# Gate and up products of two latent-only streams as seven block products, with block sums on GpSimd

## The chip, the cores and the metric

The kernel runs on one core of one Trainium2 chip. Its time is device microseconds per execution, and lower is better. The core's engines are named as in the profile: PE (TensorE, with PEld for its weight loads), DVE (VectorE), ACT (ScalarE), POOL (GpSimd) and SP (SyncE, which issues most DMAs).

## The reference, cut to what matters

Two transformer blocks of two layers each work on 512 latent tokens and 256 context tokens of width 1024, in fp32. The first block has attention layers and a chunked RWKV layer, the second a gated linear attention layer and a state-space layer. Each layer ends with a feed-forward part:

```python
def swiglu_2(h, w_in, w_out):
    g, u = jnp.split(h @ w_in, 2, axis=-1)
    return (jax.nn.silu(g) * u) @ w_out
```

with `h` = `rms_norm(x) * (1 + scale) + shift`, `w_in` of 1024 x 5632 (2816 gate columns, 2816 up columns) and `w_out` of 2816 x 1024. The last layer of each block needs no context tokens any more: its output projection and its feed-forward run on the 512 latent tokens alone. These two places are what the change touches.

## The kernel before, in words

**fp32 as three products.** Every fp32 factor is kept as two fp32r halves: hi is the cast value, lo the value minus hi. `three_pass` (L85) issues three PE products for one block, hi x hi (L87), hi x lo (L88) and lo x hi (L89), into one PSUM tile. Activations `h` are kept channel by token, 8 tiles (k) of 128 channels, and stand on the moving side; weights stand still, 128 x 128 at a time.

**The stream.** `stream` (L213) runs a list of phases. A phase has steps, and a step has two weight tiles of 128 columns, j = 0 and 1, each with up to 8 k tiles. SP loads both tiles (512 KB each) into `staged`, ACT casts them to `w_hi` (`split_hi`, L356), DVE subtracts to `w_lo` (`split_lo`, L478), one step ahead of PE; there are two sets of `w`, and one of `staged`. ACT and DVE issue the next step's halves first and then finish this one's results (`finish`). Loops are unrolled by two, so that buffer numbers are constants.

**The two latent-only streams.** `last_of_block` (L3570) makes them, once per block. Their phases: the mixer's output projection (`residual`: 4 steps of two output tiles; in the second block twice, since its input has 16 k tiles in `wide`), then three times a `swiglu` phase (8, 7 and 7 steps) and a `residual` phase that multiplies what it made by rows of `w_out`. In a `swiglu` step tile 0 is the gate and tile 1 the up columns of the same 128 hidden channels. PE makes for each tile 8 k x 3 passes over two column spans, 258 (two of them the shift column) and 256: 96 products per step. DVE scales the gate tile by `rstd` out of PSUM (L520), ACT applies Silu with the shift offset as bias (L415), DVE scales the up tile, forms the product (L549), ACT casts it to `hidden.hi` (L419) and DVE makes `hidden.lo` (L553). The residual phase adds gated results to `xT` (L530).

**Where h comes from.** In the last projection phase (`feeds`), each finished tile of `xT` is squared on ACT (L367), summed on POOL (`squares`, L644) and scaled to `h.hi` on ACT (L374) and `h.lo` on DVE (L491). PE sums the squares across channels after the first gate tile, ACT takes the root, DVE the reciprocal `rstd` (L512), and the gate and up results are scaled afterwards. In the last residual phase (`tally`) squares are summed on POOL (L654) for the next norm. Apart from these sums POOL does nothing in the two streams.

**Elsewhere**, lines that the prediction uses: in the scan of the state-space layer POOL multiplies 512-element tiles (`xr` L3158, `xd` L3162, `dx` L3167) while DVE works on `decay` (L3187, two SBUF operands), `off` (L3226, one operand in PSUM) and `y` (L3235, two SBUF operands). In the RWKV scan POOL multiplies 256-element tiles by masks (L2298).

## Time and profile before

| | us |
|---|---|
| median of 3 runs | 4818.84 |
| lowest, highest | 4803.37, 4821.34 |
| span of the profiled execution | 4821.8 |
| its PE busy | 4076.8 (85%) |
| its DVE busy | 2184.2 (45%) |
| its ACT busy | 1475.2 (31%) |
| its POOL busy | 618.4 (13%) |

The profiled execution is one run of its own. Its span goes from the first to the last instruction, and its start and end lie within a few microseconds of the program's. The mean granted clock of PE over it is 0.909 of full speed. Busy time of an engine includes the time in which an issued instruction is held up by something that is not a semaphore, so a stretched duration is itself a reading. PE's matmuls are pipelined, and their listed durations overlap: distances of their starts are what they cost. The two latent-only streams lie at 2204 to 2612 us and at 4338 to 4807 us of the span.

### The profile page before, as it was taken

What the parts mean: (1) busy time and instruction counts of PE and PEld (TensorE: products, weight loads), DVE (VectorE), ACT (ScalarE), POOL (GpSimd) and SP (SyncE); (2) the same over time, 40 slices, a digit from 0 to 9 for tenths busy, and PEclk for the clock granted to TensorE, in tenths of its full rate; (3) what the DMA queues carried; (4) which work ended last, traced back from release to release, by engine and by line L of the source; (5) the groups of instructions that cost most, each with busy time, mean ns of one, the idle gap of its engine ahead of it and who ended that gap; (6) DMA issues with size and microseconds to landing.
All of it is one profiled execution on the core that took longest, in us unless ns stands there. A gap on an engine that the chain in (4) does not pass through costs nothing. (4 is left out here: it accounts for less than half of the span.)

```text
span 4821.8 us, 85396 instructions
## 1 busy us (share of the span) xinstructions
PE 4076.8 (85%) x36072; PEld 3511.8 (73%) x36072; DVE 2184.2 (45%) x3458; ACT 1475.2 (31%) x2536; POOL 618.4 (13%) x797
## 2 busy tenths in 40 slices
PE   6686799999977757667998875799999995859999
PEld 5554588888964446666998765688888894548998
DVE  4354443334635623235444434543336853854444
ACT  2254321212234322223222333421223334633222
POOL 2010100001101333221000101100001112520000
PEclk8888899999988679888999887899999997869999
DMA  4446322222447742104332326422222344633332
...
DMA packets 677463, 527.33 MB, mean 109 GB/s; under 512 B 124157, under 2 KB 600609, under 8 KB 677120
## 3 DMA queue, kind: packets, MB, share of 16 engines
...
q14 instruction: 77, 0.63, 0.0%
...
## 5 line engine op out<-in xcount | busy, mean ns | idle before, releaser
L87 PE MATMUL acc<-h_hi,w_hi 128*128 128x258 f32 (+2 forms) x4416 | 1394.4, 316 | 46.8 <-DVE w_lo L478 32.6
L89 PE MATMUL acc<-h_hi,w_lo 128*128 128x258 f32 (+2 forms) x4416 | 1390.6, 315 | 0.0
L88 PE MATMUL acc<-h_lo,w_hi 128*128 128x258 f32 (+2 forms) x4416 | 1389.3, 315 | 0.0
L87 PEld LDWEIGHTS acc<-h_hi,w_hi 128*128 128x128 f32 x4416 | 832.6, 189 | 110.0 <-DVE w_lo L478 34.1
L88 PEld LDWEIGHTS acc<-h_lo,w_hi 128*128 128x128 f32 x4416 | 833.3, 189 | 57.8 <-issue 0.5
L89 PEld LDWEIGHTS acc<-h_hi,w_lo 128*128 128x128 f32 x4416 | 832.8, 189 | 56.2
L478 DVE TENSOR_TENSOR w_lo<-staged,w_hi 128x1024 fp32r<-128x1024 f32 (+1 forms) x414 | 486.8, 1215 | 134.8 <-ACT w_hi L356 131.9
L356 ACT CAST w_hi<-staged 128x1024 fp32r<-128x1024 f32 (+1 forms) x414 | 407.2, 1028 | 454.9 <-PE acc L89 362.8
L519 DVE COPY offset<-acc 128x2 f32<-128x2 f32 x276 | 43.7, 158 | 921.8 <-PE acc L89 918.7
L87 PE MATMUL acc<-hidden_hi,w_hi 128*128 128x512 f32 (+1 forms) x1200 | 419.4, 350 | 43.7 <-DVE hidden_lo L613 42.5
L88 PE MATMUL acc<-hidden_lo,w_hi 128*128 128x512 f32 (+1 forms) x1200 | 419.0, 349 | 0.0
L89 PE MATMUL acc<-hidden_hi,w_lo 128*128 128x512 f32 (+1 forms) x1200 | 417.9, 348 | 0.0
L87 PEld LDWEIGHTS acc<-hidden_hi,w_hi 128*128 128x128 f32 x1200 | 228.7, 191 | 73.9 <-issue 43.1
L89 PEld LDWEIGHTS acc<-hidden_hi,w_lo 128*128 128x128 f32 x1200 | 228.4, 190 | 29.3
L88 PEld LDWEIGHTS acc<-hidden_lo,w_hi 128*128 128x128 f32 x1200 | 228.8, 191 | 28.5
L419 ACT CAST hidden_hi<-up 128x768 f32 (+3 forms) x66 | 50.4, 763 | 486.5 <-DVE up L549 486.5
L415 ACT ACTIVATE gate<-gate,offset 128x512 f32<-128x512 f32 (+1 forms) x132 | 81.3, 647 | 319.6 <-DVE gate L520 319.6
L530 DVE SCALAR_TENSOR_TENSOR xT<-acc,modTsecond,xT 128x512 f32<-128x512 f32 x104 | 66.5, 665 | 244.3 <-PE acc L89 244.3
L1325 PE MATMUL probsT_ps<-ident,probs 128*128 128x128 f32 x592 | 107.9, 319 | 69.7 <-DVE probs L1435 58.5
L1325 PEld LDWEIGHTS probsT_ps<-ident,probs 128*128 128x128 f32 x592 | 75.0, 160 | 125.8 <-DVE probs L1435 103.7
L432 ACT ACTIVATE gate<-gate,offset 128x512 f32<-128x512 f32 x104 | 61.6, 631 | 337.4 <-DVE gate L520 337.4
L641 POOL COPY squares<-square 128x768 f32<-128x768 f32 (+1 forms) x8 | 6.2, 772 | 1224.5 <-ACT square L367 1224.5
...
## 6 DMA issues: line engine op xcount, KB each, us to landing
staged<-in_w_ffn_in SPq DMA_DIRECT2D x88, 512.0 KB, 4.5
staged<-in_ffn_w_in SPq DMA_DIRECT2D x88, 512.0 KB, 4.6
...
staged<-in_ssd_w_in SPq DMA_DIRECT2D x42, 512.0 KB, 4.7
rows<-acum SPq DMA_DIRECT2D x40, 512.0 KB, 5.6
...
```

The costliest lines, as they stand in the source:

```text
L87: nc.tensor.matmul(out, w[0], x[0], start=start, stop=False)
L88: nc.tensor.matmul(out, w[0], x[1], start=False, stop=False)
L89: return nc.tensor.matmul(out, w[1], x[0], start=False, stop=stop)
L356: nc.scalar.copy(ws[s].hi[:, 0:p.KT, cols], staged[:, 0:p.KT, cols]).then_inc(S["w_hi"], 1)
L415: op = nc.scalar.activation(gate[s][:, t0:t0 + tn], gate[s][:, t0:t0 + tn], ACT.Silu, bias=offset[s][0][:, b:b + 1])
L419: nc.scalar.copy(hidden.hi[:, bass.ds(i, 1), 0:TOK - lo], up[s][:, wide]).then_inc(S["hidden_hi"], 1)
L432: op = nc.scalar.activation(into, gate[j][:, t0:t0 + tn], ACT.Identity, bias=offset[s][j][:, b:b + 1])
L478: nc.vector.tensor_tensor(ws[s].lo[:, 0:p.KT, cols], staged[:, 0:p.KT, cols], ws[s].hi[:, 0:p.KT, cols].bitcast(F32), ALU.subtract).then_i ...
L519: nc.vector.tensor_copy(offset[s][j][:], a[:, 254:256])
L530: op = nc.vector.scalar_tensor_tensor(out=xt, in0=acc[2 * s + j][:, c0:c0 + tn], scalar=p.gates[:, bass.ds(2 * i + j, 1), b], in1=xt, op0= ...
L641: op = nc.gpsimd.tensor_copy(squares[:, wide], square[j][:, wide])
L1325: tr = nc.tensor.transpose(probsT_ps[:, k * P:(k + 1) * P], probs[n % 2][:, k * P:(k + 1) * P], ident[:])
```

## The change

`last_of_block` no longer calls `stream` but a new function, `lat_stream`, made for latent tokens alone. What it does:

- **Seven block products.** The gate/up product of a step is taken as a 2 x 2 product of blocks. Weights: A11 (gate columns, k 0 to 3), A12 (gate, k 4 to 7), A21 (up, k 0 to 3), A22 (up, k 4 to 7), each 128 x 4 x 128. Activations: B11, B12 (k 0 to 3, low and high 256 tokens), B21, B22 (k 4 to 7). The pieces q = 0 to 6 are A11 B11; (A21+A22)(B12-B11); (A21+A22-A11)(B22-B12+B11); A12 B21; (A21-A11)(B12-B22); (A12-A21-A22+A11) B22; A22 (B21-B22+B12-B11). Each piece is 4 k x 3 passes over 258 columns into a PSUM bank of its own: 84 products per step.
- **Weight sums.** The four sums (q = 1, 2, 4, 5) are made on POOL from the staged fp32 weights (`combine`), 128 x 512 each, for the next step. ACT casts all seven pieces and DVE makes their low parts, each into one buffer that PE has just left.
- **Results.** ACT copies banks 0 and 1 out of PSUM (`kept_m1`, `kept_m5`). DVE adds the other five banks in order, each sum with one operand in PSUM. POOL adds `kept_m5` twice (256 elements, `joined`) and scales the upper half of the up tile (`up_scaled`). DVE scales the gate and the lower half of up, forms the product and hidden's low part.
- **h.** `Sevens` holds seven combined blocks of 4 k x 258 columns. For k below 4 two are made (B11, B12-B11), for the others five at once. The pieces wait for them in the first step (`h_early`, `h_late`).
- **The rest.** `staged` has two buffers; residual steps are as before, with one PSUM bank per tile; the feed-forward phases have 8, 8 and 6 steps. `ssd_readout` writes its result into two tensors, `front` and `hidden`, in place of `wide`, and `front` is given back before `h` is allocated over it.

The core of the diff (blank lines dropped):

```diff
+    with ExitStack() as ctx:
+        sb, ps = memory(nc, ctx)
+        staged = [sb(f"staged{s}", [P, KD, 256]) for s in range(2)]
+        w = Halves(sb, "w", [P, 2 * KD * 256])
...
+        piece = lambda t, q: t[:, q * QUAD * P:(q + 1) * QUAD * P].rearrange("p (k c) -> p k c", k=QUAD)
+        sums = [sb(f"sums{n}", [P, QUAD, P]) for n in range(4)]
...
+        early, shared = sb("early", [P, QUAD, 2, HALF]), sb("shared", [P, 5 * HW])
+        late = shared[:, 0:5 * HALF].rearrange("p (n t) -> p n t", n=5)
+        u2, u3, upper, both = (shared[:, c:c + n] for c, n in ((0, HW), (HW, HW), (2 * HW, HW), (3 * HW, EXTRA + LAT)))
```

SP and PE:

```diff
+                        if then is not None and then.kind == "fast":
+                            sp.wait_ge(S["piece_ready"], n * SEVEN + (SEVEN * then.f0 + SEVEN))
...
+                        sp.dma_start(staged[s][:, 0:p.KT, j * P:(j + 1) * P],
+                                     p.w[:, :, bass.ds(i * p.stride + p.cols[j], P)]).then_inc(w_landed[s][j], 16)
+                for p in phases:
+                    steps_in(sp, p, lambda i, s: load(p, i, s))
...
+                def emptied(p, i, q):
+                    if is_step(i, 0):
+                        if q in (0, 1, 3):
+                            pe.wait_ge(S["res_used"], 2 * p.r0 - {0: 2, 1: 1, 3: 0}[q])
+                    elif q < 2:
+                        pe.wait_ge(S["kept"], 2 * i + (2 * p.f0 - 1 + q))
+                    else:
+                        pe.wait_ge(S["added"], 5 * i + (5 * p.f0 - 6 + q))
+                def fast(p, i, s):
+                    for q in range(SEVEN):
+                        pe.wait_ge(S["piece_ready"], i * SEVEN + (SEVEN * p.f0 + q + 1))
+                        emptied(p, i, q)
...
+                        for k in range(QUAD):
+                            if opening_step(p, i) and q == 0:
+                                pe.wait_ge(S["h_early"], k + 1)
+                            if opening_step(p, i) and q == 2:
+                                pe.wait_ge(S["h_late"], k + 1)
+                            mm = three_pass(nc, bank[q][:, 0:HW], (piece(w.hi, q)[:, k, :], piece(w.lo, q)[:, k, :]),
+                                            (h.hi[:, q, k, :], h.lo[:, q, k, :]), k == 0, k == QUAD - 1)
+                        mm.then_inc(S["piece_done"], 1)
```

ACT:

```diff
+                def split_piece(p, i, s, q):
+                    if is_step(i, 0):
+                        act.wait_ge(S["tile_ready"], 2 * p.r0 - (2 if q < 4 else 0))
+                    else:
+                        act.wait_ge(S["piece_done"], i * SEVEN + (SEVEN * p.f0 - 6 + q))
+                    if q in SUM_FOR:
+                        act.wait_ge(S["sum_ready"], 4 * i + (4 * p.f0 + SUM_FOR[q]))
+                        src = sums[SUM_FOR[q] - 1][:]
+                    else:
+                        landed(act, p, i, s, 1 if q == 6 else 0)
+                        src = raw(s, q)
+                    nc.scalar.copy(piece(w.hi, q), src).then_inc(S["piece_hi"], 1)
...
+                    first = is_step(i, 0) and p.f0 == 0
+                    done(0)
+                    if not first:
+                        act.wait_ge(S["added"], 5 * i + (5 * p.f0 - 3))
+                    nc.scalar.copy(kept_m1[:], bank[0][:, 0:HW]).then_inc(S["kept"], 1)
+                    ahead(0)
+                    done(1)
+                    if not first:
+                        act.wait_ge(S["joined"], 2 * i + 2 * p.f0)
+                    nc.scalar.copy(kept_m5[:], bank[1][:, 0:HW]).then_inc(S["kept"], 1)
+                    ahead(1)
+                    ahead(2)
+                    ahead(3)
...
+                    ahead(4)
+                    ahead(5)
+                    act.wait_ge(S["gate_scaled"], i + (p.f0 + 1))
+                    nc.scalar.activation(gate[:], gate[:], ACT.Silu, bias=both[:, 0:1]).then_inc(S["silu_ready"], 1)
+                    ahead(6)
+                    act.wait_ge(S["product_ready"], i + (p.f0 + 1))
+                    nc.scalar.copy(hidden.hi[:, bass.ds(i, 1), :], up[:]).then_inc(S["hidden_hi"], 1)
```

DVE:

```diff
+                def split_piece(p, i, s, q):
+                    dve.wait_ge(S["piece_hi"], i * SEVEN + (SEVEN * p.f0 + q + 1))
+                    src = sums[SUM_FOR[q] - 1][:] if q in SUM_FOR else raw(s, q)
+                    V.tensor_tensor(piece(w.lo, q), src, piece(w.hi, q).bitcast(F32), ALU.subtract).then_inc(S["piece_ready"], 1)
...
+                        V.tensor_tensor(h.lo[:, 0:2, kt, EXTRA:HW], early[:, kt], h.hi[:, 0:2, kt, EXTRA:HW].bitcast(F32), ALU.subtract
+                                        ).then_inc(S["h_early"], 1)
+                    else:
+                        k = kt - QUAD
+                        V.tensor_tensor(late[:, 0, :], late[:, 3, :], early[:, k, 1, :], ALU.subtract).then_inc(S["t2_made"], 1)
+                        V.scalar_tensor_tensor(out=late[:, 2, :], in0=xT[:, k, high], scalar=factor[:, k:k + 1], in1=late[:, 3, :],
+                                               op0=ALU.mult, op1=ALU.subtract)
+                        dve.wait_ge(S["t2_made"], k + 1)
+                        V.tensor_tensor(late[:, 4, :], late[:, 1, :], late[:, 0, :], ALU.subtract).then_inc(S["t_made"], 1)
+                        dve.wait_ge(S["h_hi"], kt + 1)
+                        V.tensor_tensor(h.lo[:, 2:SEVEN, k, EXTRA:HW], late, h.hi[:, 2:SEVEN, k, EXTRA:HW].bitcast(F32), ALU.subtract
...
+                    ahead(0)
+                    ahead(1)
+                    done(2)
+                    dve.wait_ge(S["kept"], 2 * i + (2 * p.f0 + 1))
+                    if not first:
+                        dve.wait_ge(S["joined"], 2 * i + (2 * p.f0 - 1))
+                    V.tensor_tensor(u2, bank[2][:, 0:HW], kept_m1[:], ALU.add).then_inc(S["added"], 1)
+                    ahead(2)
+                    done(3)
+                    if not first:
+                        dve.wait_ge(S["silu_ready"], i + p.f0)
+                    V.tensor_tensor(both[:, 0:HW], bank[3][:, 0:HW], kept_m1[:], ALU.add).then_inc(S["added"], 1)
+                    ahead(3)
+                    if first:
+                        dve.wait_ge(S["std_ready"], 1)
+                        V.reciprocal(rstd[:], square[0][:]).then_inc(S["rstd_ready"], 1)
+                        dve.wait_ge(S["rstd_ready"], 1)
+                    done(4)
+                    if not first:
+                        dve.wait_ge(S["joined"], 2 * i + 2 * p.f0)
+                    dve.wait_ge(S["added"], 5 * i + (5 * p.f0 + 1))
+                    V.tensor_tensor(u3, bank[4][:, 0:HW], u2, ALU.add).then_inc(S["added"], 1)
+                    ahead(4)
+                    done(5)
+                    dve.wait_ge(S["joined"], 2 * i + (2 * p.f0 + 1))
+                    V.tensor_tensor(both[:, HW:], bank[5][:, EXTRA:HW], both[:, HW:], ALU.add).then_inc(S["added"], 1)
+                    dve.wait_ge(S["added"], 5 * i + (5 * p.f0 + 4))
+                    V.tensor_tensor(gate[:], both[:, EXTRA:], rstd[:], ALU.mult).then_inc(S["gate_scaled"], 1)
+                    ahead(5)
+                    done(6)
+                    V.tensor_tensor(upper, bank[6][:, 0:HW], u3, ALU.add).then_inc(S["added"], 1)
+                    dve.wait_ge(S["added"], 5 * i + (5 * p.f0 + 5))
+                    V.tensor_tensor(up[:, 0:HALF], upper[:, EXTRA:HW], rstd[:, 0:HALF], ALU.mult).then_inc(S["pair_used"], 1)
+                    dve.wait_ge(S["up_scaled"], i + (p.f0 + 1))
+                    dve.wait_ge(S["silu_ready"], i + (p.f0 + 1))
+                    dve.wait_ge(S["pair_used"], i + (p.f0 + 1))
+                    V.scalar_tensor_tensor(out=up[:], in0=up[:], scalar=upper[:, 0:1], in1=gate[:], op0=ALU.add, op1=ALU.mult
+                                           ).then_inc(S["product_ready"], 1)
+                    ahead(6)
+                    dve.wait_ge(S["hidden_hi"], i + (p.f0 + 1))
+                    V.tensor_tensor(hidden.lo[:, bass.ds(i, 1), :], up[:], hidden.hi[:, bass.ds(i, 1), :].bitcast(F32), ALU.subtract
```

POOL:

```diff
+                def combine(p, i, s):
+                    def free(q):
+                        if not (is_step(i, 0) and p.f0 == 0):
+                            pool.wait_ge(S["piece_ready"], i * SEVEN + (SEVEN * p.f0 - SEVEN + q + 1))
+                    a11, a12, a22 = (raw(s, q) for q in (0, 3, 6))
+                    a21 = staged[s][:, 0:QUAD, P:2 * P]
+                    landed(pool, p, i, s, 1)
+                    free(1)
+                    G.tensor_tensor(sums[0][:], a21, a22, ALU.add).then_inc(S["sum_ready"], 1)
+                    landed(pool, p, i, s, 0)
+                    pool.wait_ge(S["sum_ready"], 4 * i + (4 * p.f0 + 1))
+                    free(2)
+                    G.tensor_tensor(sums[1][:], sums[0][:], a11, ALU.subtract).then_inc(S["sum_ready"], 1)
+                    free(4)
+                    G.tensor_tensor(sums[2][:], a21, a11, ALU.subtract).then_inc(S["sum_ready"], 1)
+                    pool.wait_ge(S["sum_ready"], 4 * i + (4 * p.f0 + 2))
+                    free(5)
+                    G.tensor_tensor(sums[3][:], a12, sums[1][:], ALU.subtract).then_inc(S["sum_ready"], 1)
...
+                def fast(p, i, s):
+                    then, n = following(p, i)
+                    if then is not None and then.kind == "fast":
+                        combine(then, n, 1 - s)
+                    first = is_step(i, 0) and p.f0 == 0
+                    pool.wait_ge(S["kept"], 2 * i + (2 * p.f0 + 2))
+                    pool.wait_ge(S["added"], 5 * i + (5 * p.f0 + 1))
+                    if not first:
+                        pool.wait_ge(S["gate_scaled"], i + p.f0)
+                    G.tensor_tensor(both[:, HW:], u2[:, EXTRA:HW], kept_m5[:, EXTRA:HW], ALU.add).then_inc(S["joined"], 1)
+                    pool.wait_ge(S["added"], 5 * i + (5 * p.f0 + 3))
+                    if not first:
+                        pool.wait_ge(S["hidden_ready"], i + p.f0)
+                    G.tensor_tensor(up[:, HALF:LAT], u3[:, EXTRA:HW], kept_m5[:, EXTRA:HW], ALU.add).then_inc(S["joined"], 1)
+                    if first:
+                        pool.wait_ge(S["rstd_ready"], 1)
+                    pool.wait_ge(S["joined"], 2 * i + (2 * p.f0 + 2))
+                    G.tensor_tensor(up[:, HALF:LAT], up[:, HALF:LAT], rstd[:, HALF:LAT], ALU.mult).then_inc(S["up_scaled"], 1)
```

The phases:

```diff
-        def last_of_block(modT, gain, w_out, w_ffn, tally, hidden=None):
+        def last_of_block(modT, gain, w_out, w_ffn, tally, parts=None):
             with ExitStack() as inner:
                 sb, _ = memory(nc, inner)
-                h = Halves(sb, "h", [P, KD, ONLY_LAT.width])
-                source = None if hidden else mix
-                hidden = hidden or Halves(sb, "hidden", [P, KD, LAT])
-                phases = out_phases(w_out, hidden, modT, ONLY_LAT, "x_ready" if source is not None else "")
-                phases += ffn_phases(h, hidden, *w_ffn, modT, ONLY_LAT)
+                h = Sevens(sb, "h")
+                mixers = parts or (Halves(sb, "hidden", [P, KD, LAT]),)
+                hidden, source = mixers[-1], None if parts else mix
+                w_in, w_back = w_ffn
+                phases = [LatPhase("residual", rows_of(w_out[n * D:(n + 1) * D, :]), (0, P), 2 * P, 4, x, gates_of(modT, GATE_MIX),
+                                   x_sem="" if parts else "x_ready") for n, x in enumerate(mixers)]
+                phases[-1].feeds = True
+                for f0, n in ((0, 8), (8, 8), (16, 6)):
+                    phases.append(LatPhase("fast", rows_of(w_in), (f0 * P, FF + f0 * P), P, n))
+                    phases.append(LatPhase("residual", rows_of(w_back[f0 * P:(f0 + n) * P, :]), (0, P), 2 * P, 4, hidden, gates_of(modT, GATE_FFN),
+                                           x_sem="hidden_ready", x_base=f0))
                 phases[-1].tally = True
-                stream(nc, xT, ones, ONLY_LAT, h, hidden, phases, [(modT, gain, SHIFT_FFN, SCALE_FFN, False)], source=source, tally=tally)
+                lat_stream(nc, xT, ones, h, hidden, phases, (modT, gain, SHIFT_FFN, SCALE_FFN), tally, source=source)
```

## Rows read from the trace of the kernel before

**Rows 1.** The page, busy time: busy us (share of the span) xinstructions.

```profile
PE 4076.8 (85%) x36072; PEld 3511.8 (73%) x36072; DVE 2184.2 (45%) x3458; ACT 1475.2 (31%) x2536; POOL 618.4 (13%) x797
```

**Rows 2.** Table of stretches: us, busy of each engine (x), PEclk, DMA share, GB/s.

```profile
2244.00:2609.00 365.00, 365.00 (x2617) 344.91 (x2617) 166.22 (x227) 99.91 (x123) 7.09 (x6) 1.00 0.32 93
4416.00:4508.00 92.00, 92.00 (x704) 88.60 (x704) 47.43 (x63) 30.22 (x38) 5.18 (x4) 1.00 0.32 92
```

**Rows 3.** Timeline of PE, one tile of a gate/up step: start us, us, instruction.

```profile
4574.07 0.28 PE L87 MATMUL acc<-h_hi,w_hi 128*128 128x258 f32 x1
...
4576.94 0.28 PE L87 MATMUL acc<-h_hi,w_hi 128*128 128x256 f32 x1
```

**Rows 4.** Timeline of DVE, one gate/up step [idle before it <- releaser].

```profile
4456.65 0.16 DVE L519 COPY offset<-acc 128x2 f32<-128x2 f32 x1 [4.94 <-PE acc L89]
4456.73 0.68 DVE L520 TENSOR_TENSOR up<-acc,rstd 128x512 f32<-128x512 f32 x1
4457.52 0.75 DVE L549 SCALAR_TENSOR_TENSOR up<-up,offset,gate 128x512 f32<-128x512 f32 x1
4458.96 0.69 DVE L553 TENSOR_TENSOR wide_lo<-up,wide_hi 128x512 fp32r<-128x512 f32 x1 [0.69 <-ACT wide_hi L419]
4459.91 2.36 DVE L478 TENSOR_TENSOR w_lo<-staged,w_hi 128x1024 fp32r<-128x1024 f32 x2 [0.26 <-ACT w_hi L356]
...
4468.05 0.16 DVE L519 COPY offset<-acc 128x2 f32<-128x2 f32 x1 [4.94 <-PE acc L89]
```

**Rows 5.** Timeline of DVE, a 256-element instruction that reads PSUM.

```profile
2129.59 0.42 DVE L2208 TENSOR_TENSOR grow<-big,masks 128x256 f32<-128x256 f32 x1 [3.47 <-PE big L2000]
```

**Rows 6.** Groups of instructions, 4416 to 4508: xcount | busy, mean ns | idle before.

```profile
L356 ACT CAST w_hi<-staged 128x1024 fp32r<-128x1024 f32 x16 | 15.9, 1044 | 0.0
...
L374 ACT ACTIVATE h_hi<-xT,factor 128x512 fp32r<-128x512 f32 x4 | 2.8, 708 | 0.0
```

**Rows 7.** Groups of instructions of POOL, whole span, same columns.

```profile
L2298 POOL TENSOR_TENSOR lev<-lt,masks 128x256 f32<-128x256 f32 x120 | 82.7, 730 | 0.0
...
L654 POOL TENSOR_TENSOR tally<-tally,square 128x512 f32<-128x512 f32 x14 | 18.0, 1285 | 49.1 <-ACT square L410 49.1
```

**Rows 8.** Timelines of DVE and POOL while h is made.

```profile
4411.92 0.74 DVE L491 SCALAR_TENSOR_TENSOR h_lo<-xT,factor,h_hi 128x512 fp32r<-128x512 f32 x1
4413.32 1.28 DVE L491 SCALAR_TENSOR_TENSOR h_lo<-xT,factor,h_hi 128x512 fp32r<-128x512 f32 x1 [0.65 <-ACT h_hi L374]
...
4412.75 1.30 POOL L644 TENSOR_TENSOR squares<-squares,square 128x512 f32<-128x512 f32 x1 [4.07 <-ACT square L367]
```

**Rows 9.** Lines 3226, 3235, 3167: ns min/median/max; timelines of DVE and POOL.

```profile
L3226 DVE TENSOR_TENSOR off<-off_ps,by_token x32: 675/678/684, 4074.1 to 4248.1; 128x512 f32<-128x512 f32 x32
...
L3235 DVE TENSOR_TENSOR y<-y,dx x16: 691/764/1566, 4075.6 to 4247.5; 128x512 f32<-128x512 f32 x16
...
L3167 POOL TENSOR_TENSOR dx<-xt,skip x16: 1037/1046/2027, 4066.4 to 4235.5; 128x512 f32<-128x512 f32 x16
...
4137.92 1.49 DVE L3187 TENSOR_TENSOR decay<-decay,cb 128x1024 f32<-128x1024 f32 x1
...
4138.28 2.03 POOL L3167 TENSOR_TENSOR dx<-xt,skip 128x512 f32<-128x512 f32 x1
```

**Rows 10.** Timeline of DVE, the reciprocal of a stream's first gate/up step.

```profile
4440.33 3.35 DVE L512 RECIPROCAL rstd<-square 128x512 f32<-128x512 f32 x1 [1.71 <-ACT square L392]
```

**Rows 11.** The page, DMA issues: KB each, us to landing.

```profile
staged<-in_w_ffn_in SPq DMA_DIRECT2D x88, 512.0 KB, 4.5
```

**Rows 12.** Timeline of PE at the lower clock; table of stretches.

```profile
53.06 0.63 PE L87 MATMUL acc<-h_hi,w_hi 128*128 128x512 f32 x1
53.49 0.63 PE L88 MATMUL acc<-h_lo,w_hi 128*128 128x512 f32 x1
...
1738.00:2118.00 380.00, 266.40 (x10026) 248.49 (x10028) 122.67 (x294) 96.49 (x299) 122.39 (x178) 0.89 0.20 46
4250.00:4337.00 87.00, 38.23 (x224) 37.19 (x224) 36.30 (x40) 27.94 (x20) 18.02 (x4) 0.58 0.41 148
```

308 lines of the change are left out of this document (300 added, 8 removed).

## The prediction

> **What bounds the kernel now.** I read the page's busy shares first: PE is busy 85% of the span and DVE less than half of it [rows 1]. An average over forty stages does not say what one stage is worth, so I next read the table of stretches for the two latent-only streams. In both, PE is busy for the whole stretch at full clock, while DVE is busy 45 to 52% and POOL next to nothing [rows 2]. There every microsecond taken off PE would be a microsecond gained, as long as no other engine takes its place.
>
> Third, the start times of single matmuls. Their listed durations overlap, so I use distances of starts. The 24 products of a 258-column span take 4576.94 - 4574.07 = 2.87 us [rows 3], 0.1196 us each. A gate/up step has 96 products, half of them two columns narrower, and the same DVE instruction comes back every 4468.05 - 4456.65 = 11.40 us [rows 4]: 96 x 0.119, PE's time and nothing else. Two streams have 22 such steps each: 250.8 us per stream, 501.6 us in all, 10% of the span.
>
> **PE's part.** A new step is 7 x 4 x 3 = 84 products of 258 columns: 84 x 0.1196 = 10.05 us, 1.35 us less. Over 44 steps that is 59 us. The residual products keep their number, whether split 8, 7, 7 or 8, 8, 6, and their pace.
>
> **DVE's part.** In the old step DVE makes two low parts of weights (2.36 us for both), scales two accumulators, forms the product and one low part of hidden; it idles 4.94 us before the up tile [rows 4]. The new step, in nominal durations: seven low parts of 512 elements at 0.69 (the row of the same size and kind, hidden's low part) = 4.83; five sums of 256 to 258 elements with one operand in PSUM at 0.42 [rows 5] = 2.10; gate x rstd 0.69; the upper half x rstd 0.42; the product 0.75; hidden's low part 0.69. Sum 9.48 us for 16 instructions. An instruction that does not wait starts about 0.08 us before the previous one ends (4456.73 against 4456.65 + 0.16), one that waits for the previous result about 0.11 after it (4457.52 against 4456.73 + 0.68) [rows 4]. With 12 of the first kind and 3 of the second: 9.48 - 0.96 + 0.33 = 8.85 us. So DVE would use 88% of a 10.05 us step, before anything disturbs it. ACT makes seven casts of half the old size (about 0.6 each by the 1.04 of 1024 elements), two copies out of PSUM, one Silu and one cast, near 6.4 us [rows 6]; it stays covered.
>
> **POOL's part.** It is idle in these steps now. A sum of two full 512-element operands takes 1.29 us, a 256-element one 0.73 [rows 7]. Four block sums, two joins and one scaling: 4 x 1.29 + 3 x 0.73 = 7.35 us, alone well inside the step. **The question is whether DVE and POOL can do this at the same time.** The trace answers it. DVE makes h_lo, with two operands in SBUF, in 0.74 us when POOL rests. The one issued at 4413.32 takes 1.28, and POOL's sum runs from 4412.75 to 4414.05: DVE ends 0.55 us after POOL, which is what 512 elements stream in. It did nothing while POOL ran [rows 8]. The scan stage shows the other direction: POOL's dx, 1.04 us at its median, takes 2.03 at 4138.28, and ends 0.90 us after DVE's decay (4140.31 against 4139.41), which was itself stretched. In that same stage DVE's instruction with one operand in PSUM never goes beyond 0.684 in 32 times, while the one with two in SBUF reaches 1.566 [rows 9]. So the two engines exclude one another whenever DVE reads two SBUF operands.
>
> What one instruction takes from the other: DVE 0.55 us for 512 elements, 0.29 for 256. POOL: 0.90 of 1.04 after its release means 0.14 of start-up outside; so 1.15 of 1.29 and 0.59 of 0.73. Per step POOL holds the path 4 x 1.15 + 3 x 0.59 = 6.37 us, DVE ten 512-element instructions and one of 256, 5.8 us. Together **12.2 us, more than the old 11.40.** That is the floor of a steady step. For the value I walk the order of the code, one DVE instruction between two of POOL. The first join (0.59) runs beside a PSUM sum (0.42 - 0.08) and costs DVE 0.26; the second join 0.3 (beside another); the scaling 0.6; the first block sum 0.8 (beside the sum for `upper`); the other three about 1.1 each. That is 5.26, less 0.06 of start-up hidden each of six times: 4.9. So T = 8.85 + 4.9 = **13.75 us**. Behind a blocked low part stand, in order on DVE, the PSUM sums that empty PE's banks and the next low part, so PE, done in 10.05, waits about a quarter of the time.
>
> The Trainium skill, SBUF — State Buffer, "Who interferes with whom", has the same exclusion but says that the one who starts holds the pair for the whole instruction. By that, with whole durations, a step would be 7.35 + 7.38 = 14.7 us and the sum below about 4949; the rows' 0.55 us remainder speaks for the shorter hold, and I keep the rows' value.
>
> **A phase and a stream.** DVE sets the pace, and PE runs ahead of it by up to six pieces. From the end of the residual tile in front, the last low part of the first step is there after about 3.0 us (residual update 0.75, three low parts). Each further step adds T. After the last one DVE has hidden's low part, four PSUM sums, gate x rstd, the joins in between and the first plain low part (1.2) to do before PE gets residual weights: about 5.5 us. So a phase of n steps lasts (n - 1) T + 8.5; for 8, 8 and 6 steps 19 T + 25.5 = 286.8 us against 250.8: **+36 us per stream**.
>
> **The opening step.** Before, one h tile per residual tile was prepared by one ACT and one DVE instruction. Now each of the last four needs about 0.7 (ACT scale, [rows 6]), three DVE instructions of 0.42, an ACT cast and a DVE subtraction of 1280 elements. Scaled from the rows of 1024 these are 1.3 and 1.5 us: about 5 us in series per tile, with one buffer for all. A residual step's two tiles need 10 us where PE needs 10.9, and DVE has 2.8 us of low parts and the updates besides. I put the last h 12.9 us after the last residual tile. PE covers 2.9 with the first two pieces: a hole of 10 us. The reciprocal of 3.35 us [rows 10] falls partly into it. I take +11 per stream; bounds 5 (the chain half hidden) and 15 (the reciprocal bare and a slow clock after the hole). The few first instructions of a stream, the split of `wide` into `front` and `hidden`, the second staging buffer and the same DMA bytes (4.5 us to land, one step ahead, [rows 11]) I cost at nothing: PE's or DVE's work of a whole step covers a load, and without that cover its 4.5 us would be paid.
>
> **Sum.** 2 x (36 + 11) = +94 us on the profiled span of 4821.8, which is 3 us above the median of the three runs. On the median: **4913 us**, +2%.
>
> **Rivals.**
> 1. *PE's saving arrives.* If POOL's sums fell into DVE's PSUM sums and gaps, T would be PE's 10.05. Phases 22 x 10.05 = 221, so -30 a stream; opening +11 and three junctions of 2 us give it back in part: 2 x -13 = -26, **4793**. For it: DVE alone needs 8.85. Against it: the floor of 12.2 counts such overlap as perfect already. The turning point is a step of 11.3 us: only below it does a stream come out faster. Chance 0.07.
> 2. *Holds shorter than I read.* If they were a twelfth shorter than at the floor and all else hid, T = 11.2: 19 x 11.2 + 25.5 - 250.8 + 11 = -1.5 a stream, **4816**. Anything from 10.7 to 11.9 stays within 0.5% (24 us), about what a measurement of this kernel can tell from no change. Against it stands that the walk above already comes to 1.5 us over the floor. Chance 0.08.
> 3. *The clock falls.* With holes in each step PE could be granted the lower level. At 1.2 GHz 512 columns start 0.43 us apart [rows 12], so 258 take 0.22 and a step 18.5: 22 x 18.5 - 250.8 + 11 = +167 a stream, **5153**. For it: a stretch where PE is busy 44% had a mean grant of 0.58. Against it: one with PE busy 70% kept 0.89 [rows 12], and the new step has 73%. The Trainium skill, TensorE: Matmul & The Clock Gate, "HAM oscillation — how this bites in real kernels", tells of kernels whose PE cools again at each wait; by it alone the time would be the 5153 of this rival. No row here shows a step like the new one. Chance 0.05.
>
> That the change does not do what it says (PE still 96 products) is excluded by its loops.
>
> **How the numbers follow.** The forecast has 0.80. Its ends: T = 12.2 and an opening of 9 give 2 x (6.5 + 9) = +31, 4850; nothing of POOL hidden but 0.34 under each of two PSUM sums, T = 8.85 + 7.35 - 0.7 = 15.5, with opening 15, gives 2 x (69 + 15) = +168, 4987. I take 4850 to 4985; it leaves all three rivals outside, 0.20 together. Faster 0.07, same 0.08, slower 0.85.
>
> **What would show it.** Right: gate/up steps 13 to 14.5 us apart; PE busy near 75% in them, waiting for `w_lo`; DVE's low parts from 0.69 to well over 1.5 us, the PSUM sums still 0.42; POOL's sums up to 1.9; one PE hole near 10 us per stream at the first step, for `h_lo`. Wrong: steps at 10 to 11 us, or low parts all at 0.69, or a grant of 0.5 in the steps.

## The result, and the profile after

The changed kernel takes **4898.03 us** (median of 4 runs, 4892.11 to 4899.25) against 4816.9 for the kernel before (4 runs): ratio 1.0168, 95% interval 1.0151 to 1.0184. The forecast was 4913, with 4850 to 4985. Measured once more, beside experiment 6, the ratio was 1.0167 (1.0147 to 1.0187).

The page of the changed kernel, with its span, its busy shares and its costliest group of the new products:

```profile
span 4895.9 us, 86612 instructions
...
PE 4066.8 (83%) x35544; PEld 3481.3 (71%) x35544; DVE 2526.1 (52%) x3852; ACT 1591.1 (32%) x2860; POOL 1033.7 (21%) x1105
...
L87 PE MATMUL bank<-h_hi,w_hi 128*128 128x258 f32 x1232 | 360.3, 292 | 79.3 <-DVE w_lo L1017 59.8
```

Against [rows 1], PE lost only 10 us of busy time in a span 74 us longer, while DVE gained 342 us and POOL 415. The last line says what PE now waits for: the low part of a weight piece (`w_lo`, made by DVE).

The stretches that answer to [rows 2], and one around the start of the second gate/up phase of the second stream:

```profile
core 0: us, PE busy (x) PEld busy (x) DVE busy (x) ACT busy (x) POOL busy (x), PEclk, DMA share, GB/s
2244.00:2609.00 365.00, 323.29 (x2161) 298.26 (x2161) 304.26 (x375) 141.90 (x254) 200.64 (x148) 0.96 0.29 81
4416.00:4508.00 92.00, 78.49 (x396) 66.35 (x395) 60.42 (x67) 35.93 (x57) 32.07 (x23) 0.93 0.20 58
4602.00:4713.00 111.00, 102.62 (x712) 95.21 (x710) 91.26 (x112) 39.75 (x77) 67.70 (x49) 1.00 0.28 76
```

The third stretch, at 4602, holds 31 us of residual products and then steady steps. In it the clock stays at 1.00, DVE is busy 82% of the time and POOL 61%. Where [rows 2] had PE at 100%, it now has holes. In the two stretches of [rows 2] the granted clock was 1.00 before; now it is 0.96 and 0.93. The account of the prediction below, under the steps put at nothing, tells where it fell.

One steady gate/up step on DVE, from its first PSUM sum (`u2`) to the same of the next step; it answers to [rows 4]:

```profile
start us, us, engine line op out<-in xcount [idle before <-releaser]
4639.02 0.41 DVE L1082 TENSOR_TENSOR shared<-bank,kept_m 128x258 f32<-128x258 f32 x1
4639.36 0.68 DVE L1017 TENSOR_TENSOR w_lo<-sums,w_hi 128x512 fp32r<-128x512 f32 x1
...
4640.30 0.89 DVE L1017 TENSOR_TENSOR w_lo<-staged,w_hi 128x512 fp32r<-128x512 f32 x1
...
4643.10 1.23 DVE L1017 TENSOR_TENSOR w_lo<-sums,w_hi 128x512 fp32r<-128x512 f32 x1
4644.25 0.41 DVE L1106 TENSOR_TENSOR shared<-bank,shared 128x258 f32<-128x258 f32 x1
4644.70 1.06 DVE L1108 TENSOR_TENSOR up<-shared,rstd 128x256 f32<-128x256 f32 x1
4645.90 1.56 DVE L1112 SCALAR_TENSOR_TENSOR up<-up,shared,gate 128x512 f32<-128x512 f32 x1
4647.38 1.79 DVE L1017 TENSOR_TENSOR w_lo<-staged,w_hi 128x512 fp32r<-128x512 f32 x1
4649.10 1.78 DVE L1116 TENSOR_TENSOR hidden_lo<-up,hidden_hi 128x512 fp32r<-128x512 f32 x1
...
4652.01 0.41 DVE L1082 TENSOR_TENSOR shared<-bank,kept_m 128x258 f32<-128x258 f32 x1
```

and POOL in the same step:

```profile
4639.57 1.06 POOL L1203 TENSOR_TENSOR shared<-shared,kept_m 128x256 f32<-128x256 f32 x1 [1.62 <-issue]
4641.60 1.03 POOL L1207 TENSOR_TENSOR up<-shared,kept_m 128x256 f32<-128x256 f32 x1 [0.97 <-DVE shared L1097]
4642.71 1.07 POOL L1211 TENSOR_TENSOR up<-up,rstd 128x256 f32<-128x256 f32 x1
4643.75 1.73 POOL L1155 TENSOR_TENSOR sums<-staged 128x512 f32<-128x512 f32 x1
4645.61 1.30 POOL L1159 TENSOR_TENSOR sums<-sums,staged 128x512 f32<-128x512 f32 x1
4646.87 1.75 POOL L1161 TENSOR_TENSOR sums<-staged 128x512 f32<-128x512 f32 x1
4648.59 1.74 POOL L1164 TENSOR_TENSOR sums<-staged,sums 128x512 f32<-128x512 f32 x1
```

The reader is to see three things. The step lasts 4652.01 - 4639.02 = **12.99 us**, and DVE has no idle time in it, in the lines left out either. The sums with an operand in PSUM all last 0.41, while low parts of one and the same size last 0.68, 0.89, 1.23 and 1.79. And the two engines take turns: POOL's third sum ends at 4648.62, DVE's low part beside it 0.55 later (4649.17); POOL's fourth sum ends at 4650.33, 1.16 after that; DVE's hidden_lo ends 0.55 later again (4650.88). These are the two holds of the prediction, 0.55 and 1.15 ([rows 7], [rows 8] and [rows 9]), now in a chain.

What PE waited for in that phase, the second (4633 to 4731):

```profile
engine line waited for: us in total, times, longest us
PE bank L87 <- DVE w_lo L1017: 9.3, 9, 1.7
...
```

The opening of the second stream, on DVE: the update of the last two projection tiles, the combined blocks of `h` made from them, and the low parts of weights behind those:

```profile
4474.97 1.40 DVE L1049 SCALAR_TENSOR_TENSOR xT<-bank,modTsecond,xT 128x512 f32<-128x512 f32 x2
...
4482.42 0.43 DVE L1030 TENSOR_TENSOR shared<-shared,early 128x256 f32<-128x256 f32 x1 [0.85 <-ACT shared L918]
...
4483.16 1.48 DVE L1034 TENSOR_TENSOR shared<-shared 128x256 f32<-128x256 f32 x1
4485.97 2.56 DVE L1036 TENSOR_TENSOR h_lo<-shared,h_hi 128x1280 fp32r<-128x1280 f32 x1 [1.32 <-ACT h_hi L928]
...
4489.65 3.44 DVE L1017 TENSOR_TENSOR w_lo<-staged,w_hi 128x512 fp32r<-128x512 f32 x2
```

and PE's waits from 4430 to 4510:

```profile
PE bank L87 <- DVE h_lo L1036: 9.7, 2, 6.3
PE bank L87 <- DVE w_lo L1017: 3.8, 3, 2.3
...
```

PE left the last projection tile at 4470.0. DVE updated the last two tiles only at 4474.97, because low parts slowed by POOL stood ahead of them, then took 5.9 us for each tile's h in series (the lines of the first of the two are left out). The last `h_lo` was there at 4488.5, 18.6 us after PE's last residual product, and DVE was through these lines at 4493.1, 23 us after it, before its first PSUM sum.

**Where the time went.** From the starts of PE's products, in the second stream (us; a phase is counted from the end of the work in front of it to the start of the work behind it):

| | before | after | difference | predicted |
|---|---|---|---|---|
| projection, 16 tiles | 88.8 | 92.6 | +3.8 | 0 |
| first gate/up phase (8 steps) | 91.9 | 117.3 | +25.4 | +23.9 |
| second (7, now 8 steps) | 79.4 | 96.2 | +16.8 | +25.3 |
| third (7, now 6 steps) | 79.4 | 70.0 | -9.4 | -2.2 |
| three residual phases | 120.2 | 124.9 | +4.6 | 0 |
| stream | | | +41.2 | +47 |

The column "predicted" is (n - 1) x 13.75 + 8.5 for each phase, with 11 more in the first, less the time before. The first stream came to +37.9 (417.9 before, 455.8 after). Together that is +79 in the two profiled executions, whose spans differ by 74. The rest of the kernel, where nothing was changed, took between 3924 and 3944 us in the ten traces of this case, so 5 us there say nothing.

### The profile page after: what moved, and what is told of

The parts are those of the page before. It is cut to its first block and busy times, and to the rows that moved or that the text cites. A ratio compares the mean times of both kernels' runs of the same rounds, so it can differ in the third digit from the quotient of the medians.

```text
span 4895.9 us, 86612 instructions
## 1 busy us (share of the span) xinstructions
PE 4066.8 (83%) x35544; PEld 3481.3 (71%) x35544; DVE 2526.1 (52%) x3852; ACT 1591.1 (32%) x2860; POOL 1033.7 (21%) x1105
## 5 line engine op out<-in xcount | busy, mean ns | idle before, releaser
L87 PE MATMUL acc<-h_hi,w_hi 128*128 128x512 f32 (+1 forms) x3008 | 997.0, 331 | 46.2 <-DVE w_lo L478 34.2
L89 PE MATMUL acc<-h_hi,w_lo 128*128 128x512 f32 (+1 forms) x3008 | 994.9, 331 | 0.0
L88 PE MATMUL acc<-h_lo,w_hi 128*128 128x512 f32 (+1 forms) x3008 | 993.0, 330 | 0.0
L87 PEld LDWEIGHTS acc<-h_hi,w_hi 128*128 128x128 f32 x3008 | 566.9, 188 | 108.9 <-DVE w_lo L478 35.3
L88 PEld LDWEIGHTS acc<-h_lo,w_hi 128*128 128x128 f32 x3008 | 568.0, 189 | 57.0
L89 PEld LDWEIGHTS acc<-h_hi,w_lo 128*128 128x128 f32 x3008 | 567.4, 189 | 56.1
L87 PE MATMUL bank<-h_hi,w_hi 128*128 128x258 f32 x1232 | 360.3, 292 | 79.3 <-DVE w_lo L1017 59.8
L89 PE MATMUL bank<-h_hi,w_lo 128*128 128x258 f32 x1232 | 353.2, 287 | 0.0
L88 PE MATMUL bank<-h_lo,w_hi 128*128 128x258 f32 x1232 | 352.8, 286 | 0.0
L88 PEld LDWEIGHTS bank<-h_lo,w_hi 128*128 128x128 f32 x1232 | 237.9, 193 | 0.6 <-issue 0.5
L88 PEld LDWEIGHTS acc<-hidden_lo,w_hi 128*128 128x128 f32 x960 | 183.4, 191 | 19.3
## 6 DMA issues: line engine op xcount, KB each, us to landing
wmod<-in_mod_w SPq DMA_DIRECT2D x16, 1536.0 KB, 10.2
```

The lines of the kernel that those rows point to most:

```text
L87: nc.tensor.matmul(out, w[0], x[0], start=start, stop=False)
L88: nc.tensor.matmul(out, w[0], x[1], start=False, stop=False)
L89: return nc.tensor.matmul(out, w[1], x[0], start=False, stop=stop)
```

## The experiments

Experiments 1 to 5 and 7 ran on one chip, where the kernel before has a median of 4807.94 and 4808.54 us in two sets of runs. Experiments 6 and 8 ran on another, where it has 4809.74. So ratios are compared between experiments, not medians. All kernels below are edits of the changed kernel. "Steady step" is the mean distance between DVE's products for `up` in both streams, without the last two distances of each phase, which are shorter (12.3 and about 8 us in the changed kernel). "First piece" is the time from a stream's first DVE instruction (the memset of `eps`) to its first product for `up` on DVE; "excess" is the first gate/up phase less the second, both of 8 steps, on PE, in the second stream, and so the price of the opening. In the kernel before the first phase exceeds the second by one step and 1.1 us. "Stream ends" are the ends of the last residual product, counted from the same memset. Changes of a few microseconds are read from these, since the four runs of one kernel spread by up to 27 us.

| kernel | ratio (95%) | steady step (range) | first piece, stream 1, 2 | excess |
|---|---|---|---|---|
| before | 1 | 11.37 | 68.2, 108.5 | |
| changed | 1.0168 (1.0151 to 1.0184) | 12.96 | 89.7, 132.8 | 21.1 |
| no sums | 0.9938 (0.9920 to 0.9956) | 10.08 (9.87 to 10.44) | 85.4, 124.5 | 13.0 |
| sums made, unused | 1.0157 (1.0138 to 1.0177) | 12.96 | 89.6, 131.5 | 21.1 |
| sums on DVE | 1.0102 (1.0072 to 1.0132) | 12.24 (11.90 to 12.49) | 87.0, 130.4 | 19.3 |
| order of the opening | 1.0142 (1.0124 to 1.0160) | 12.96 | 87.4, 128.7 | 19.2 |
| two `late` buffers | 1.0145 (1.0117 to 1.0173) | 12.96 | 84.0, 127.5 | 15.7 |
| and first sums on DVE | 1.0138 (1.0113 to 1.0162) | 12.96 | 82.6, 124.0 | 13.9 |
| sums on DVE, two buffers | 1.0095 (1.0067 to 1.0124) | 12.29 (11.90 to 12.50) | 79.5, 120.1 | 12.6 |
| changed, again | 1.0167 (1.0147 to 1.0187) | 12.96 | 89.6, 131.3 | 21.3 |

**1. No sums.** POOL's four sums per step are left out, and the four pieces take raw blocks of the same size, so the products are not those of the reference; DVE, ACT and PE issue the same instructions.

```diff
-                k, j = {0: (0, 0), 3: (1, 0), 6: (1, 1)}[q]
+                k, j = {0: (0, 0), 1: (0, 1), 2: (0, 0), 3: (1, 0), 4: (0, 1), 5: (1, 0), 6: (1, 1)}[q]
...
-                    src = sums[SUM_FOR[q] - 1][:] if q in SUM_FOR else raw(s, q)
+                    src = raw(s, q)
...
                 def combine(p, i, s):
+                    return
```

> Leaves out the four weight sums: pieces 1, 2, 4 and 5 take a raw block in their place. Theory A (POOL's sums hold the path that DVE's two-operand instructions need): without them DVE needs about 8.6 + 0.75 = 9.35 us per step, so PE's 10.1 sets the pace; steps 10.1 instead of 12.97 us apart, about 46 us less per stream, total near 4806 us. Rival B (DVE and ACT wait for the results of the sums): the same, so this run alone does not tell them apart. Rival C (DVE's and PE's own work is the bound, POOL is beside it): steps stay at 12.5 to 13 us, total near 4895.

Measured 4782.58 us (4774.81 to 4789.27), ratio 0.9938. The end of a step and of the next, on DVE:

```profile
4568.02 0.75 DVE L1108 SCALAR_TENSOR_TENSOR up<-up,shared,gate 128x512 f32<-128x512 f32 x1
...
4569.46 0.69 DVE L1112 TENSOR_TENSOR hidden_lo<-up,hidden_hi 128x512 fp32r<-128x512 f32 x1
...
4576.30 1.23 DVE L1013 TENSOR_TENSOR w_lo<-staged,w_hi 128x512 fp32r<-128x512 f32 x1
...
4577.90 0.43 DVE L1104 TENSOR_TENSOR up<-shared,rstd 128x256 f32<-128x256 f32 x1
4578.46 0.75 DVE L1108 SCALAR_TENSOR_TENSOR up<-up,shared,gate 128x512 f32<-128x512 f32 x1
```

Without the sums the product is 0.75 again, hidden_lo 0.69, the half scaling 0.43 (1.56, 1.78 and 1.06 with them). Only the low parts beside what POOL still does stay longer: 1.23 beside its scaling. In this second phase a step is 10.44 us here and 10.13 otherwise, against PE's 84 x 0.1196 = 10.05. In the first phase, which DVE enters late, the steps are 9.9 to 10.2. So rival C, that PE's and DVE's own work is the bound, falls. The sums cost 0.023 of 4808, some 110 us, of which 95 lie in the two streams of the traces, and PE's saving is real as soon as DVE lets it through. The time is 24 us below the 4806 of A and B. Of these, 9 are the chip, on which the kernel before is that much faster too, 3 lie in the streams (92 were expected of them), and the rest lies outside them, where no line differs. This run alone does not say whether POOL's work in itself or ACT's and DVE's wait for its results costs the time.

**2. Sums made, unused.** As above, but POOL makes its sums, and nothing reads them (SP alone waits for them before it loads over their operands). It leaves out the same part of the computation.

```diff
+                            sp.wait_ge(S["sum_ready"], 4 * n + (4 * then.f0 + 4))
...
-                    src = sums[SUM_FOR[q] - 1][:] if q in SUM_FOR else raw(s, q)
+                    src = raw(s, q)
```

> Leaves the four weight sums on POOL with all their waits, but nobody reads them: the pieces take raw blocks, as in e1. Theory A (holding of the path): nothing changes, steps 12.97 us apart, low parts of 1.7 us beside the sums, total 4898 +- 12 us. Rival B (latency from sum to cast to low part): steps fall to 10.1 us, total near 4806 us.

Measured 4890.84 us (4876.00 to 4892.74), ratio 1.0157, the changed kernel's own within the intervals.

```profile
4650.25 1.58 DVE L1109 SCALAR_TENSOR_TENSOR up<-up,shared,gate 128x512 f32<-128x512 f32 x1
4651.76 1.78 DVE L1014 TENSOR_TENSOR w_lo<-staged,w_hi 128x512 fp32r<-128x512 f32 x1
...
4663.22 1.57 DVE L1109 SCALAR_TENSOR_TENSOR up<-up,shared,gate 128x512 f32<-128x512 f32 x1
```

Neither ACT nor DVE waits for POOL's sums, DVE has no idle time in the step, and it is 4663.22 - 4650.25 = 12.97 us long all the same. It is the running of POOL beside DVE that costs, not the lateness of its results: theory A holds, B falls.

**3. Sums on DVE.** The four sums go to DVE, each ahead of the low part that needs it; POOL keeps the joins and the scaling.

```diff
+                def combine(p, i, s, n):
+                    if n == 1:
+                        landed(dve, p, i, s, 0)
+                        landed(dve, p, i, s, 1)
+                    if n in (2, 4):
+                        dve.wait_ge(S["sum_ready"], 4 * i + (4 * p.f0 + n // 2))
...
+                    V.tensor_tensor(sums[n - 1][:], a, b, op).then_inc(S["sum_ready"], 1)
...
                 def split_piece(p, i, s, q):
+                    if q < 4:
+                        combine(p, i, s, q + 1)
```

> The four sums move from POOL to DVE, the most loaded engine, one in front of each of the low parts 0 to 3; joins and scaling stay on POOL. Theory A: four holds that cost DVE 0.64 + 0.81 + 1.10 + 1.09 = 3.64 us per step go, four instructions at a pace of 0.61 come: steps 12.97 - 3.64 + 2.44 = 11.8 us, 19 x 1.2 x 2 = 45 us less, total near 4852 us. Rival D (the sums on POOL were mostly beside DVE's work, DVE simply has too much): steps 12.97 + 2.4 = 15.4 us, total near 4990 us.

Measured 4858.32 us (4850.07 to 4876.76), ratio 1.0102; steps of 11.90 to 12.49 us, 12.24 in the mean. The shortest kind of step, and what is longer in the one behind it:

```profile
4632.06 0.75 DVE L1127 SCALAR_TENSOR_TENSOR up<-up,shared,gate 128x512 f32<-128x512 f32 x1
...
4638.40 0.90 DVE L1025 TENSOR_TENSOR sums<-staged,sums 128x512 f32<-128x512 f32 x1
...
4643.97 0.75 DVE L1127 SCALAR_TENSOR_TENSOR up<-up,shared,gate 128x512 f32<-128x512 f32 x1
...
4645.63 0.69 DVE L1131 TENSOR_TENSOR hidden_lo<-up,hidden_hi 128x512 f32 x1 [0.31 <-ACT hidden_hi L991]
...
4649.59 1.23 DVE L1032 TENSOR_TENSOR w_lo<-sums,w_hi 128x512 fp32r<-128x512 f32 x1
...
4656.42 0.75 DVE L1127 SCALAR_TENSOR_TENSOR up<-up,shared,gate 128x512 f32<-128x512 f32 x1
```

DVE does four instructions more and its step is shorter, by 0.72 us in the mean and by 1.06 at the best. A sum costs it 0.60 where it makes it itself and 0.91 on average where POOL makes it (3.64 for four, by the step above: 0.64, 0.81, 1.10 and 1.09). By A that gives 11.8. The first step shown, 11.91, is close to it. The next takes 12.45: DVE now waits 0.31 for ACT's cast of hidden, and the first join costs a low part 0.54 where it cost a sum 0.21 in the step before. So the direction is A's and D falls, while the streams became 28 us shorter in all and not 45. Even the shortest step is over the old 11.40, so moving the sums does not save the change.

**4. The order of the opening.** The table shows 21 us of opening where 11 were predicted. Here each h tile is prepared right behind its own residual tile, and two low parts of weights fill DVE's wait for ACT's cast.

```diff
-                        for j in range(2):
-                            prepare(2 * i + j)
+                            prepare(2 * i + j, fills[j])
...
+                        for work in fill:
+                            work()
                         dve.wait_ge(S["h_hi"], kt + 1)
```

> Only the order in the mixer's projection: DVE prepares each h tile right behind its residual update instead of both behind the second update, and low parts 2 and 3 of the first step fill the wait for the last hi cast. Nothing in a steady step changes. Theory E (the opening costs about 24 us per stream because DVE, which sets the pace, enters the first phase some 20 us late): DVE saves one chain of 5 us twice, less what the fills cost: 6 to 10 us per stream, total near 4882 us, steps still 12.97. Rival F (the opening's cost is PE's hole of 12.7 us and the slow clock behind it, and DVE catches up later): the hole shrinks by as much, but the time by less than 2 us per stream, total 4894 or more.

Measured 4882.78 us (4870.40 to 4887.26), ratio 1.0142. The ratio is 0.0026 lower, 12.5 us, as E has it, but the traces bear out only part of that: the first pieces come 2.3 and 4.1 us earlier, and the excess falls by 1.9, where E had 6 to 10 per stream and F less than 2. The streams end 5.3 and 1.7 us earlier, but in the second trace of the changed kernel (experiment 8) they do so by 1.8 and 2.6 with no edit at all. The direction is E's; the size is at the border of F's, and this run does not decide between the two.

**5. Two `late` buffers.** The T operations of both tiles of a residual step stand ahead of their casts and low parts, which takes a second buffer of 128 x 1280.

```diff
-        late = shared[:, 0:5 * HALF].rearrange("p (n t) -> p n t", n=5)
+        lates = [t[:, 0:5 * HALF].rearrange("p (n t) -> p n t", n=5) for t in (shared, scratch)]
...
                         for j in range(2):
-                            prepare(2 * i + j)
+                            combined(2 * i + j)
+                        for j in range(2):
+                            low_part(2 * i + j)
```

> The changed kernel with one thing done otherwise at each stream's opening: the late h tiles get two `late` buffers instead of one, so that the T operations of a pair of tiles stand together ahead of their casts and low parts. Steps should stay 12.97 us apart under every theory. Theory E (VectorE sets the pace of the first phase, and it enters that phase late because the chain of each late h tile, some 5.9 us from T operations over ScalarE's cast to the low part, runs one after the other): about 6 us of a pair's chain come off the series, the first product piece of a stream comes 8 to 12 us earlier after the eps memset (132.8 us in the second stream of the changed kernel), and the total falls by 16 to 24 us, to about 4865 to 4873 us beside a kernel before of 4808. Theory F (the opening is set by TensorE's residual tiles and not by VectorE's entry): the first product piece moves by less than 2 us and the total by less than 4 us, to no less than 4885.

Measured 4879.57 us (4876.93 to 4885.53), ratio 1.0145. The first pieces come 5.6 and 5.3 us earlier, the excess falls by 5.4, the streams end 5.6 and 3.1 earlier: more than F allows, half of what E said. The time lies between E's 4873 and F's 4885. The operations of the last pair say why:

```profile
4459.46 1.51 DVE L1038 TENSOR_TENSOR shared<-shared 128x256 f32<-128x256 f32 x1
4460.89 1.49 DVE L1034 TENSOR_TENSOR scratch<-scratch,early 128x256 f32<-128x256 f32 x1
4462.31 1.48 DVE L1035 SCALAR_TENSOR_TENSOR scratch<-xT,factor,scratch 128x256 f32<-128x256 f32 x1
4463.71 1.48 DVE L1038 TENSOR_TENSOR scratch<-scratch 128x256 f32<-128x256 f32 x1
```

The waits for ACT are gone (DVE has no idle time here), but four operations of 256 elements take 1.48 to 1.51 instead of 0.42 to 0.48: with all of DVE's work in a row, each meets one of POOL's four instructions of that stretch (two sums of squares, two block sums of the second step). Taking the idle time away gave POOL a victim.

**6. First sums on DVE.** The same, with the four sums of each stream's first gate/up step on DVE.

```diff
                 def split_piece(p, i, s, q):
+                    if q < 4 and opening_step(p, i):
+                        combine(p, i, s, q + 1)
```

> The kernel with two `late` buffers, and with the four block sums of each stream's first gate/up step alone moved from GpSimd to VectorE (four times 0.61 us more for VectorE, while GpSimd no longer runs beside the combinations of the last four h tiles); all later sums stay on GpSimd, so steady steps should stay 12.97 us apart. Theory E with exclusion (two buffers gave only 5.3 to 5.6 us because six of VectorE's instructions there took 1.48 us instead of 0.42 to 0.48 beside GpSimd's sums, some 6 us): the first product piece comes another 3 to 5 us earlier, near 123 to 125 us after the eps memset of the second stream and 79 to 81 in the first, and the time is 6 to 10 us below that of the kernel with two buffers alone: a ratio to before of 1.0125 to 1.0135. Theory F (what is left of the opening is TensorE's residual tiles and ScalarE's casts): the first product piece stays within 1 us of 127.5, and the ratio at 1.0145 or above.

Measured 4879.82 us (4864.67 to 4890.32), ratio 1.0138. The first pieces are 82.6 and 124.0: as E said in the second stream, 1.6 us late in the first; the streams end 1.1 and 4.2 us before those of experiment 5, 5 together where 6 to 10 were expected. F falls. In the ratio the difference from experiment 5 is 0.0007, well inside the intervals. The reason given was wrong in part: two of the six instructions of 1.48 us are low parts of 1280 elements, which take that long undisturbed, and the other four are still there, since the POOL work beside them is not the first step's:

```profile
4462.17 2.82 POOL L1201 TENSOR_TENSOR squares<-squares,square 128x512 f32<-128x512 f32 x2 [9.59 <-ACT square L924]
4464.94 1.44 POOL L1184 TENSOR_TENSOR sums<-staged 128x512 f32<-128x512 f32 x1
4466.52 1.27 POOL L1188 TENSOR_TENSOR sums<-sums,staged 128x512 f32<-128x512 f32 x1
```

What came earlier is the tile pair before: its second h_lo is 1.48 instead of 2.58, and four low parts of weights with their four sums take 4.82 us where the four low parts beside POOL's sums took 5.72.

**7. Sums on DVE and two buffers.** Experiments 3 and 5 together.

> The four weight sums on VectorE and the joins on GpSimd (steps 11.9 us apart instead of 12.97), together with the two `late` buffers at the opening. If both gains add up (exclusion A and opening E), steps are 11.9 us apart, and the time is that of the kernel with the sums on VectorE (1.0102 of before) less 16 to 24 us: about 4834 to 4842 us beside a kernel before of 4808, still slower than before. If only the first holds, 4855 to 4860 us. Below 4808 it would come only if a step were shorter than about 11 us, which VectorE's own 18 instructions do not allow.

Measured 4856.23 us (4850.97 to 4861.97), ratio 1.0095. Against experiment 3 the first pieces are 7.5 and 10.3 us earlier, the excess falls from 19.3 to 12.6, and the streams end 6.6 and 9.5 earlier: both gains add up in the streams, 16 us, the lower end of what was expected. The ratios show 3 of them, and a median of 4856 is what was expected if only the first gain held. The intervals of the two ratios are wide enough for 16, and no more can be said. The steps are 11.90 to 12.50 us again, not 11.9. It is the fastest version that computes the same, and still slower than before.

**8. The changed kernel again**, on the chip of experiment 6.

> The changed kernel as it is, on the chip of the experiments, so that differences of few microseconds between it and them need no scaling. Every theory: ratio to before 1.0168 as measured, between 1.015 and 1.0185; steps 12.97 us apart, first product piece 132.8 us after the eps memset in the second stream.

Measured 4887.34 us (4884.99 to 4897.39), ratio 1.0167; first pieces 89.6 and 131.3. In the second stream that is 1.5 us less than in the first profile, and the streams end 1.8 and 2.6 us earlier: differences of about this size between two traces say nothing. The excess is steadier, 21.3 against 21.1.

Not tried: making the sums once in a stage where PE is the bound and both engines have room. The first experiment bounds what it could bring: 0.6% below the kernel before, less what it costs.

## Why the prediction was right, and where it was not

**What bounded the kernel, and PE's part**: right. A piece's 12 products take 1.445 us in the new trace (0.1204 each; predicted 0.1196), and without the sums a step is 10.08 in the mean.

**The exclusion of DVE and POOL**: right, and shown by experiment 2. Low parts went from 0.68 to 1.79, PSUM sums stayed at 0.41, POOL's sums reached 1.75.

**DVE's own work**: predicted 8.85 per step, measured 8.6 (12.97 less 4.39 of stretching). Half of the 0.25 is in the durations (0.68 and 0.41 where 0.69 and 0.42 were used), half in the three dependent starts, which come 0.03, 0.04 and 0.14 us after the result and not 0.11 each.

**The walk through blocked time**: 4.9 predicted, 4.39 measured by subtracting undisturbed durations in the step shown: 0.21 and 0.54 at low parts beside the joins and the scaling (1.16 predicted for these three), 0.64, 0.81, 1.10 and 1.09 at POOL's four sums (0.8 and three times 1.1). The second join, priced at 0.3, cost nothing, and the second sum 0.81 where 1.1 stood: it starts at 4645.61, 0.29 before the product that it holds up, while DVE still ends the half scaling and pauses behind it. T = 12.97 instead of 13.75.

The Trainium skill, SBUF — State Buffer, "Who interferes with whom", says that a DVE instruction with two SBUF inputs contends with a GpSimd instruction that reads SBUF, and, in its point on the two-port modes, that whoever issues first has the shared pair for the whole instruction. With whole durations the estimate was 14.7 us a step. The trace agrees with the exclusion and not with that time: DVE ends 0.55 us after POOL, and POOL 1.15 us after DVE, each less than the instruction's own 0.69 and 1.29. By that estimate a stream would have come out 18 us longer than the rows gave, and the rows' value was already too high.

**The phase formula**: (n - 1) T + 8.5 was mis-sized. With the measured T it gives 99.3 and 73.4 us; the second and third phases took 96.2 and 70.0. The last step of a phase has no next gate/up step to prepare: its interval between products is 8.33 us, not T. The formula priced that in its 5.5 us of tail, some 3 us too high. Together with T this made the two later phases 8.5 and 7.3 us cheaper than predicted.

**The opening**: +11 was mis-sized. The excess of the first phase over the second is 21.1 us, 20 more than before the change, and 18 of it lie above the formula. Two things failed. The first is the size of the delay: the last h was put 12.9 us after the last residual tile and came 18.6 after it. The chain took 5.9 us per tile, predicted about 5, and the updates ahead of it began only 5.0 us after PE's last residual product, behind low parts that POOL's sums had stretched. That PE waited 9.7 us for `h_lo`, where one hole of 10 was predicted, is luck: these are two holes of 3.4 and 6.3, and with its waits for `w_lo` and `xT` PE stood for 14.2 us between 4430 and 4510. The second is the sentence that the hole is what the stream pays. PE's hole is not the price where DVE sets the pace: DVE began the first steady step 23 us behind PE's last residual product, and in the changed kernel it never catches up. The reciprocal of 3.34 us, taken to fall partly into the hole, lies bare on DVE (it stands between two low parts in the trace). Leaving out POOL's sums alone takes 8.1 us off the excess, two buffers 5.4, moving the sums to DVE 1.8, and the last two together 8.5. No run both left out the sums and had two buffers. What makes up the 12.6 us that remain, beyond the reciprocal, was not taken apart.

**Steps put at nothing**: residual phases and projection cost 8.4 us more in the second stream. For the residual phases the traces show what: PE's clock. At the end of a phase DVE makes PE wait 2.0 to 2.7 us for the first plain low part of the residual weights, and behind that wait the granted clock fell in some cases and not in others. The first and second residual phase of the second stream, in the changed kernel and with the sums on DVE (experiment 3), both of 192 products (columns as in the stretches above):

```profile
4587.27:4633.09 45.82, 45.81 (x194) 37.49 (x195) 20.50 (x22) 8.71 (x11) 9.28 (x6) 0.96 0.33 93
4729.31:4773.54 44.23, 44.23 (x194) 36.33 (x195) 20.46 (x22) 8.70 (x11) 9.27 (x6) 1.00 0.34 97
...
4561.78:4607.47 45.69, 45.69 (x194) 37.40 (x195) 20.37 (x26) 8.90 (x11) 0.00 (x0) 0.97 0.33 93
4699.75:4743.97 44.22, 44.22 (x194) 36.33 (x195) 20.29 (x26) 8.91 (x11) 0.00 (x0) 1.00 0.34 96
```

The last two are those of experiment 3. POOL's work beside them makes no difference: with 9.3 us of it or with none, the phase takes 44.2 us where the clock stayed at 1.00 and 45.7 to 45.8 where it fell. Behind 4588 products start 0.43 us apart for a while, the lower level of [rows 12], and before and after that 0.23. In nine traces of edited and unedited new kernels all such phases of the first stream took 43.8 us without a fall (43.7 before the change), 45.2 to 45.5 with one and 46.7 with a longer fall. So a fall costs a residual phase about 1.6 us, and the second stream of the changed kernel has two of them. The projection's 3.8 us have no wait in them: more of its first products start at the lower level (14 against 7, some 1.4 us), and the others start 0.233 us apart where it was 0.227. That pace differed between the traces of new kernels (0.229 in experiments 4 and 8), and why is not shown.

Of the **signs** that were named, two were missed narrowly. The steps are 12.96 us apart, not 13 to 14.5. PE is busy 85% of the steady steps by its listed times, and 78% by its products (84 x 0.1204 of 12.97), not near 75%. And the PE hole of 10 us came as two.

So the total, 4898 against 4913, is nearer than its terms, and that is luck: the later phases were 15.8 us per stream too dear, the first phase with its opening 1.5 and the parts at nothing 8.4 too cheap. Of the **rivals**, PE's saving arrives (4793) and short holds (4816) both needed a step under 11.3 to 11.9, and it was 12.97; experiment 1, at 4783, is the first of them made true by taking the sums away. The third, the clock's fall in each step (5153), did not come: over the steady steps of the first phase, 4493 to 4585, the mean grant is 1.00 with PE busy 85%, and over those of the second, 4633 to 4729, 0.98, with a phase no longer than in experiment 8 (96.2 us in both), where it is 1.00. But the clock did fall outside them, to 1.2 GHz, for part of each opening (mean 0.67 from 4472 to 4493, behind waits of 2.3 and 6.3 us) and at the residual phases above. In the opening this cost nothing that shows, since DVE sets the pace there: the first phase of the first stream took 117.58 us with a mean grant of 0.93 in the changed kernel and 117.58 with 0.96 in experiment 2. The Trainium skill, TensorE: Matmul & The Clock Gate, "HAM oscillation — how this bites in real kernels", tells of a kernel whose PE is throttled again at every wait; the trace shows that at some of the waits between phases, and not in each steady step, as the 5153 needed.
